# Moving the split of the hidden operands, and the operand sums, to other steps of the feed-forward rounds

## The chip, the core and the metric

The kernel runs on one core of one Trainium2 chip. The metric is device time in microseconds (us); lower is better. All operands are fp32. TensorE multiplies them as fp32r, a reduced format, in three products (high x high, high x low, low x high), so every operand is split beforehand: ScalarE casts it to its high part, and VectorE subtracts that from the original to get the low part.

## The reference, cut to what matters

```python
def swiglu(h, w_in, w_out):
    gu = h @ w_in
    gate, up = gu[..., :D_FF], gu[..., D_FF:]
    return (jax.nn.silu(gate) * up) @ w_out

h = h + 0.5 * swiglu(rmsnorm(h, ffn1_norm), ffn1_w_in, ffn1_w_out)   # D 2048, D_FF 5632, 256 tokens
...                                                                  # pooling and gated linear attention
h = h + 0.5 * swiglu(rmsnorm(h, ffn2_norm), ffn2_w_in, ffn2_w_out)
...                                                                  # two attention layers
```

Only the two feed-forward blocks (ffn1, ffn2) are touched by the change.

## The kernel before, in words

**Stages.** Each feed-forward block is cut into three thirds of the hidden columns, and each third into two stages: `ffnX_in0`, `ffnX_out0`, `ffnX_in1`, `ffnX_out1`, `ffnX_in2`, `ffnX_out2`. An `in` stage (kind `ffn_in`) multiplies the 256 tokens by two slices of `w_in` (gate and up) and makes hidden values, 256 columns per step `k`; an `out` stage (kind `ffn_out`) multiplies those by `w_out`. The hidden values have to be turned (columns onto partitions) before the `out` stage can use them as operand.

**Rounds.** `s.rounds` lists the rounds of a stage. A narrow round (`round_`, `wide` is None) handles one `k` in eight chunks `c` of weights. A wide round (`wide_round`) handles two `k` at once, in eight steps `c` of two weight units each (unit `i` = 2c and 2c + 1). In steps c = 2 and c = 5 (`SEVEN`) the block product is done with seven products instead of eight, which needs sums of weight tiles (GpSimd, `weight_sums`, L1382; split by `weight_sums_hi` and `weight_sums_lo`) and, once per stage, sums of operand tiles (VectorE, `operand_sums`, L2170; cast on ScalarE by `operand_sums_hi`, L1799; low part by `operand_sums_lo`, L2183). In `in0` the rounds are k = 0, k = 1 (narrow), then wide 1, 2, 3; in `in1` wide 0 to 3; in `in2` wide 0, 1, then k = 4, k = 5; `out0` and `out1` have wide 0, 1; `out2` is narrow.

**Order.** Each engine runs a list that is written out by hand, and takes it strictly in order; semaphores tie the lists together. Weights land in `raw` (eight places), ScalarE casts unit i to `whi` (`wide_hi`, L1784; place i modulo 4, so it waits until TensorE has used unit i - 4), VectorE subtracts to `wlo` (`wide_lo`, L2154), and TensorE waits for `lo_done` of the unit before it multiplies. So the splits run at most four units ahead of TensorE.

**The way of the hidden values.** VectorE makes them in `hid` and turns 32x32 blocks into `hidq` (in `finish_wide`, L2214, which stands in step c = 2 of the next wide round, or in `evacuate`, L2082, for a narrow one). SyncE stores `hidq` to DRAM in four DMAs per k (`store_hidden`, L1265) and loads it back in another order into `hidf` with one (`move_hidden`, L1273); the issues stand in SyncE's list between the loads of weights, in a wide round at i = 12 (both stores) and i = 15 (both moves). Then ScalarE casts `hidf` into the high operand (`hidden_hi`, L1689, two casts per k, behind a wait for the move) and VectorE makes the low one (`hidden_lo`, L2033). `hidden_behind` (L355) and `halves_behind` (L363) say which k is handled in which round. Before the change, `hidden_hi` and `hidden_lo` of the two k of the wide round before stand in step c = 5 of a wide round, behind the splits of units 10 and 11 and of the weight sums:

```python
if c == 5:
    for s_, k_ in halves_behind(s, wide):
        hidden_hi(s_, k_, k_ % 2)
    if s.name[-3:] == "in0" and wide == 1:
        for k_ in range(2):
            hidden_hi(s, k_, k_)
```

There are eight such pairs in each block: wide 2 and 3 of `in0`, wide 0 of `out0`, wide 1, 2, 3 of `in1`, wide 0 of `out1`, wide 1 of `in2`. The k = 0 and k = 1 of `in0` are handled in c = 5 of its wide 1. The operand sums of `in0` are spread over chunks 4 to 7 of its k = 1.

Of the kernel before, what the change touches and what calls it, by code (L numbers as in the profile page):

```python
# [42 lines left out]
CH = 8  # L43
# [81 lines left out]
def build(nc, A, out, upto=None):  # L125
    ctx = ExitStack()
    with ctx:
# [226 lines left out]

        def hidden_behind(s, k, u, peeled, behind):  # L355

            if s.kind == "ffn_in":
                return (s, 4, 0) if k == 5 and behind == 1 else None
            if s.kind == "ffn_out" and peeled and k < behind:
                return s.hid_of, s.hid_of.n - behind + k, (s.hid_of.n - behind + k) % 2  # L360
            return None
# [1272 lines left out]
        def _(act):  # L1634
# [191 lines left out]
            def wide_round(s, wide):  # L1826

                n = wides.index((s.name, wide))
                for c in range(2, CH):
                    wide_hi(s, wide, 2 * c)  # L1830
                    if c == CH - 1:
                        act.wait_ge(p_full, n + 1)
                        if n:
                            act.wait_ge(parts_added, n)
                        act.copy(parts_out[:, 0, :], bank[4][:, :]).then_inc(p1_out, 1)
                    wide_hi(s, wide, 2 * c + 1)
                    if c in SEVEN:
                        weight_sums_hi(s, wide, SEVEN.index(c))
                    if c == 3:
                        if s.kind == "ffn_out" and wide == 0:  # L1840
                            operand_sums_hi(s, 1)
                        if s.kind == "ffn_in" and wide == 3:
                            operand_sums_hi(after(s, 2 * wide)[0], 0)
                    if c == 5:
                        for s_, k_ in halves_behind(s, wide):
                            hidden_hi(s_, k_, k_ % 2)
                        if s.name[-3:] == "in0" and wide == 1:
                            for k_ in range(2):
                                hidden_hi(s, k_, k_)

            def placed(s, k, t):

# [49 lines left out]
            for n, s in enumerate(stages):  # L1902
                nxt = stages[n + 1] if n + 1 < len(stages) else None

                def second_half(k, u):
                    peeled = isinstance(k, int)
                    for c in range(4, CH):
                        if s is s0 and peeled and k == 0:
                            x_split_hi(c)
                        split_hi(s, k, c, 1 if s.kind == "ple" or s.tiles == 12 else 2)  # L1910
                        for b in s.mid.get(c - 2, []) if peeled and k == 0 and s.kind != "ple" else []:
                            operand_hi(s, b, u)
                        if s.kind == "ple" and c == 4:
                            ple_out(s, 0)
                            act.wait_ge(sem("mean_var_done"), 1 if s.name == "ple0" else 2)
                            act.activation(std, mv[:, :, 1], ACT.Sqrt, bias=lneps_c).then_inc(sem("ln_root_done"), 1)
                        if s.kind == "ple" and c == 6:
                            ple_out(s, 1)
                        if s is s0 and peeled and k == 0 and c == CH - 1:
                            x_squares(0)  # L1920
                        if s.name[-3:] == "in0" and k == 1 and c >= 6:
                            operand_sums_hi(s, c - 6)
                        if peeled:
                            beside_act(act, s.name, k, c - 4)
                    for b in batches_of(s, k, peeled):
                        operand_hi(s, b, u)
                    if s.kind == "ln_out" and k == 1:
                        p_split_hi(s)
                    made = hidden_behind(s, k, u, peeled, 1)
                    if made:  # L1930
                        hidden_hi(*made)

                def round_(k, u):
                    peeled = isinstance(k, int)
                    if s.kind == "ln_out" and k == 2:
                        act.preload_act_table_set("sqrt_and_others")
                        if s.name == "a_out":
                            act.wait_ge(sem("norm_columns_in"), 16)
                    second_half(k, u)
                    following = after(s, k)  # L1940
                    if following and following[2] is not None:
                        begin_wide(following[0], following[2], (s, k, None))
                        return
                    if following:
                        first_half(following[0], following[1], peeled)
                    if peeled and k == 0 and s.name in NORMED:
                        root(NORMED.index(s.name))
                    if s.kind != "ple":
                        evacuate(s, k, u)
                    if s.name == "mix_pool" and k == 0:  # L1950
                        act.wait_ge(sem("pool_in"), 80)
                        for g in range(0, 4, 2):
                            ins = act.copy(ae["band_exact"][:, g:g + 2, :, :], ae["band"][:, g:g + 2, :, :])
                        ins.then_inc(sem("band_cast"), 1)
# [19 lines left out]
        def _(dve):  # L1974
# [271 lines left out]
            def wide_round(s, wide):  # L2246

                before = ahead_of(s, 2 * wide)
                for c in range(2, CH):
# [6 lines left out]
                    if c == 2 and before[2] is not None:  # L2256
                        finish_wide(before[0], before[2])
                    if c == 3:
                        if s.kind == "ffn_out" and wide == 0:
                            operand_sums(s, 1)  # L2260
                        if s.kind == "ffn_in" and wide == 3:
                            operand_sums(after(s, 2 * wide)[0], 0)
                    if c == 4:
                        if s.kind == "ffn_out" and wide == 0:
                            operand_sums_lo(s, 1)
                        if s.kind == "ffn_in" and wide == 3:
                            operand_sums_lo(after(s, 2 * wide)[0], 0)
                    if c == 5:
                        for s_, k_ in halves_behind(s, wide):
                            hidden_lo(s_, k_, k_ % 2)  # L2270
                        if s.name[-3:] == "in0" and wide == 1:
                            for k_ in range(2):
                                hidden_lo(s, k_, k_)

            PLE, GATES = ("ple0", "ple1"), ("gate0", "gate1")

# [57 lines left out]
            for n, s in enumerate(stages):  # L2334
# [4 lines left out]
                def round_(k, u):  # L2339
                    peeled = isinstance(k, int)  # L2340
# [7 lines left out]
                    for c in range(4, CH):  # L2348
# [3 lines left out]
                            split_lo(s, k, c, 1 if s.kind == "ple" or s.tiles == 12 else 2)  # L2352
                        for b in s.mid.get(c - 2, []) if peeled and k == 0 and s.kind != "ple" else []:
                            operand_lo(s, b, u)
                        if s.name[-3:] == "in0" and k == 1 and c < 6:
                            operand_sums(s, c - 4)
                        if s.name[-3:] == "in0" and k == 1 and c == CH - 1:
                            for i in range(2):
                                operand_sums_lo(s, i)
                        if s.kind == "gate" and k and c in (5, 6):  # L2360
                            scale_or_shift(s, k, c - 5)
                        if s.kind == "ple" and c == 7:
# [7 lines left out]
                    made = hidden_behind(s, k, u, peeled, 1)  # L2370
                    if made:
                        hidden_lo(*made)
                    following = after(s, k)
                    if following and following[2] is not None:
                        begin_wide(following[0], following[2], (s, k, None))
# [60 lines left out]
```

## Time and profile before

| what | value |
|---|---|
| median of 3 runs | 2670.87 us (2670.21 to 2671.24) |
| the profiled execution, its own time | 2671.24 us |
| its span, first to last instruction | 2669.5 us |
| TensorE (PE) busy | 2657.8 us |
| VectorE (DVE) busy | 1893.8 us |
| ScalarE (ACT) busy | 1393.3 us |
| GpSimd (POOL) busy | 420.4 us |
| HBM traffic over the span | 206 GB/s |

PE is TensorE's matmuls, PEld its weight loads, SPq SyncE's issues of DMAs. Times in the trace count from the first instruction. ffn1 lies at about 8 to 665 us, ffn2 at about 1020 to 1675 us. A wide round lasts 42.2 us. In a timeline row the bracket at the end tells how long the engine sat idle just before and what ended that idle time.

### The profile page before, as it was taken

Reading aid. Unit: us, or ns where it says so; the run is one execution under the profiler, and the core shown is the slowest. Engines: PE = TensorE matmul, PEld = TensorE weight load, DVE = VectorE, ACT = ScalarE, POOL = GpSimd, SP = SyncE. Lnnn points to the kernel's source line nnn. Section 1 sums busy time; section 2 is a strip of 40 time slices with the busy share of each in tenths; the row PEclk is TensorE's granted clock in tenths of the full one; section 3 lists DMA queues with packets and bytes.
Section 4 is the critical chain, followed back from the end, with each engine's and each line's share of the span. In section 5 each row is a group of like instructions: output and inputs, shape, how many; then the busy total and the mean of one; then the engine's idle time right before and its main releaser. Section 6 shows DMA issues by size and latency. Waiting matters only on the chain.

```text
span 2669.5 us, 32827 instructions
## 1 busy us (share of the span) xinstructions
PE 2657.8 (100%) x12038; PEld 2192.9 (82%) x12038; DVE 1893.8 (71%) x2308; ACT 1393.3 (52%) x1836; POOL 420.4 (16%) x272
## 2 busy tenths in 40 slices
PE   9999999999999999999999999999999999999999
PEld 7888888888888788888888888887888888888887
DVE  7888888876645466788888886758565576566566
ACT  6555555454544445555455454555554464675463
POOL 1333332330000001333343330030000000020000
PEclk9999999999999999999999999999999999999999
DMA  9767677667745466666576667755467576546754
GB/s 305 230 198 235 196 229 224 204 220 243 255 144 173 146 218 212 214 227 218 183 245 207 215 213 232 247 190 158 135 188 255 167 234 213 176 143 206 239 181 135
DMA packets 348577, 550.91 MB, mean 206 GB/s; under 512 B 40992, under 2 KB 120096, under 8 KB 347648
## 3 DMA queue, kind: packets, MB, share of 16 engines
q1 hardware_dynamic: 346624, 539.90, 63.3%
q0 software_dynamic: 1648, 8.86, 1.0%
q8 instruction: 96, 1.57, 0.2%
q14 instruction: 65, 0.53, 0.1%
q10 hardware_dynamic: 144, 0.04, 0.0%
HBM read 525.59 MB, written 23.07 MB: 206 GB/s over the span
## 4 chain that ended last, share of the span: by engine, by line
PE 97%; POOL 1%; DMA 1%; SPq 0%; ACT 0%; DVE 0%; issue 0%; ACTq 0%; DVEq 0%
PE bank L1500 17%; PE bank L1502 17%; PE bank L1501 17%; PE bank L1567 14%; PE bank L1568 14%; PE bank L1569 14%; POOL rope_b L947 1%; DMA raw<-in_ffn_w_in_dram 1%; PE bank L1459 1%; PE bank L889 0%; PE bank L1137 0%; PE bank L873 0%; PE bank L1117 0%; PE bank L571 0%; PE bank L843 0%
## 5 line engine op out<-in xcount | busy, mean ns | idle before, releaser
L1998 DVE TENSOR_TENSOR wlo<-raw,whi 128x1024 fp32r<-128x1024 f32 (+3 forms) x559 | 642.1, 1158 | 542.8 <-ACT whi L1649 537.9
L1649 ACT CAST whi<-raw 128x1024 fp32r<-128x1024 f32 (+3 forms) x559 | 548.8, 990 | 649.5 <-PE bank L1502 623.5
L2158 DVE TENSOR_TENSOR wlo<-raw,whi 128x1024 fp32r<-128x1024 f32 (+1 forms) x416 | 552.4, 1360 | 129.4 <-ACT whi L1789 126.8
L1789 ACT CAST whi<-raw 128x1024 fp32r<-128x1024 f32 (+1 forms) x416 | 411.3, 998 | 414.3 <-PE bank L1569 408.3
L1500 PE MATMUL bank<-whi,p_hi 128*128 128x512 f32 x1184 | 465.6, 393 | 3.0 <-DVE wlo L1998 3.0
L1502 PE MATMUL bank<-whi,p_lo 128*128 128x512 f32 x1184 | 461.1, 389 | 0.0
L1501 PE MATMUL bank<-wlo,p_hi 128*128 128x512 f32 x1184 | 460.9, 389 | 0.0
L1500 PE MATMUL bank<-whi,q_hi 128*128 128x512 f32 x864 | 340.6, 394 | 0.5 <-DVE wlo L1998 0.5
L1502 PE MATMUL bank<-whi,q_lo 128*128 128x512 f32 x864 | 336.6, 390 | 0.0
L1501 PE MATMUL bank<-wlo,q_hi 128*128 128x512 f32 x864 | 336.3, 389 | 0.0
L1392 POOL TENSOR_TENSOR w_sums<-raw 128x512 f32<-128x512 f32 x52 | 89.0, 1712 | 1141.5 <-DMA raw<-in_ffn_w_in_dram 619.1
L1500 PEld LDWEIGHTS bank<-whi,p_hi 128*128 128x128 f32 x1184 | 222.4, 188 | 52.5 <-issue 5.7
L1567 PE MATMUL bank<-whi,p_hi 128*128 128x512 f32 x676 | 263.6, 390 | 0.0
L1567 PE MATMUL bank<-whi,q_hi 128*128 128x512 f32 x676 | 263.6, 390 | 0.0
L1568 PE MATMUL bank<-wlo,q_hi 128*128 128x512 f32 x676 | 263.1, 389 | 0.0
L1568 PE MATMUL bank<-wlo,p_hi 128*128 128x512 f32 x676 | 263.1, 389 | 0.0
L1569 PE MATMUL bank<-whi,p_lo 128*128 128x512 f32 x676 | 263.0, 389 | 0.0
L1569 PE MATMUL bank<-whi,q_lo 128*128 128x512 f32 x676 | 263.0, 389 | 0.0
L1502 PEld LDWEIGHTS bank<-whi,p_lo 128*128 128x128 f32 x1184 | 222.2, 188 | 46.6
L1501 PEld LDWEIGHTS bank<-wlo,p_hi 128*128 128x128 f32 x1184 | 222.4, 188 | 45.5 <-issue 0.2
L1500 PEld LDWEIGHTS bank<-whi,q_hi 128*128 128x128 f32 x864 | 162.2, 188 | 34.7 <-issue 2.0
L1502 PEld LDWEIGHTS bank<-whi,q_lo 128*128 128x128 f32 x864 | 162.2, 188 | 34.2
(382 smaller groups left out, 3294.2 us busy)
## 6 DMA issues: line engine op xcount, KB each, us to landing
raw<-in_ffn_w_in_dram SPq DMA_DIRECT2D x704, 256.0 KB, 3.7
raw<-in_ffn_w_out_dram SPq DMA_DIRECT2D x320, 256.0 KB, 3.8
raw<-in_w_in_a_dram SPq DMA_DIRECT2D x192, 256.0 KB, 3.2
raw<-in_w_in_mix_dram SPq DMA_DIRECT2D x128, 256.0 KB, 3.1
raw<-in_w_ple_gate_dram SPq DMA_DIRECT2D x128, 256.0 KB, 3.7
raw<-in_w_in_b_dram SPq DMA_DIRECT2D x128, 256.0 KB, 3.1
raw<-in_w_out_mix_dram SPq DMA_DIRECT2D x64, 256.0 KB, 3.3
raw<-in_w_o_a_dram SPq DMA_DIRECT2D x64, 256.0 KB, 3.7
```

What stands on the lines that cost most here:

```text
L947: ins = eng.tensor_tensor(dst, x, f, ALU.mult)
L1392: pool.tensor_tensor(w_sums[:, 0, :], raw[:, a_, 0, :], b12, ALU.add)
L1500: pe.matmul(o, xht, wh, start=(kt == t_first), stop=False)
L1501: pe.matmul(o, xht, wl, start=False, stop=False)
L1502: ins = pe.matmul(o, xlt, wh, start=False, stop=(kt == t_last))
L1567: pe.matmul(o, xh, wh, start=start, stop=False)
L1568: pe.matmul(o, xh, wl, start=False, stop=False)
L1569: return pe.matmul(o, xl, wh, start=False, stop=stop)
L1649: act.copy(whi[:, c % SPLIT, 0:n, 0:w], raw[:, c, 0:n, 0:w]).then_inc(hi_done, 1)
L1789: act.copy(whi[:, i % SPLIT, 0:n, :], raw[:, i % CH, 0:n, :]).then_inc(hi_done, 1)
L1998: dve.tensor_tensor(wlo[:, c % SPLIT, 0:n, 0:w], raw[:, c, 0:n, 0:w], whi[:, c % SPLIT, 0:n, 0:w].bitcast(F32), ALU.subtract).then_inc(lo_ ...
L2158: dve.tensor_tensor(wlo[:, i % SPLIT, 0:n, :], raw[:, i % CH, 0:n, :], whi[:, i % SPLIT, 0:n, :].bitcast(F32), ALU.subtract).then_inc(lo_d ...
```

## The change

1. `hidden_hi` and `hidden_lo` for the pairs of `halves_behind` stand in step c = 4 of the wide round instead of c = 5, on both engines. SyncE's list is the same: stores at i = 12, moves at i = 15.
2. In `in0`, k = 0 is split at the end of the second half of round k = 1 (through `hidden_behind`, with behind = 1) instead of in c = 5 of wide 1; k = 1 is split in c = 3 of wide 1.
3. In `in0`, the operand sums with their casts and low parts stand all together at the end of round k = 1, after that `hidden_hi` and `hidden_lo`, ahead of `begin_wide` (which starts with `wide_hi` and `wide_lo` of unit 0).
4. `hidden_behind` gives the same answers as before for every other round, and for SyncE (behind = 2) in all of them.

```diff
         def hidden_behind(s, k, u, peeled, behind):
-            if s.kind == "ffn_in":
-                return (s, 4, 0) if k == 5 and behind == 1 else None
+            if s.kind == "ffn_in" and k >= behind and s.rounds[-1][1] is None and k == 4:
+                return None
+            if s.kind == "ffn_in" and k == 5 and behind == 2:
+                return None
+            if s.kind == "ffn_in" and not (peeled and k < behind):
+                return s, k - behind, (u - behind) % 2
...
# ScalarE, wide_round
                     if c == 3:
+                        if s.name[-3:] == "in0" and wide == 1:
+                            hidden_hi(s, 1, 1)
...
-                    if c == 5:
+                    if c == 4:
                         for s_, k_ in halves_behind(s, wide):
                             hidden_hi(s_, k_, k_ % 2)
-                        if s.name[-3:] == "in0" and wide == 1:
-                            for k_ in range(2):
-                                hidden_hi(s, k_, k_)
...
# ScalarE, second_half and round_
-                        if s.name[-3:] == "in0" and k == 1 and c >= 6:
-                            operand_sums_hi(s, c - 6)
...
                     second_half(k, u)
+                    if s.name[-3:] == "in0" and k == 1:
+                        for i in range(2):
+                            operand_sums_hi(s, i)
...
# VectorE, wide_round
                     if c == 3:
+                        if s.name[-3:] == "in0" and wide == 1:
+                            hidden_lo(s, 1, 1)
...
-                    if c == 5:
                         for s_, k_ in halves_behind(s, wide):
                             hidden_lo(s_, k_, k_ % 2)
-                        if s.name[-3:] == "in0" and wide == 1:
-                            for k_ in range(2):
-                                hidden_lo(s, k_, k_)
...
# VectorE, round_
-                        if s.name[-3:] == "in0" and k == 1 and c < 6:
-                            operand_sums(s, c - 4)
-                        if s.name[-3:] == "in0" and k == 1 and c == CH - 1:
-                            for i in range(2):
-                                operand_sums_lo(s, i)
...
                     if made:
                         hidden_lo(*made)
+                    if s.name[-3:] == "in0" and k == 1:
+                        for i in range(2):
+                            operand_sums(s, i)
+                        for i in range(2):
+                            operand_sums_lo(s, i)
```

On VectorE the loop over `halves_behind` so falls into the `if c == 4:` that stands above it.

## Rows read from the trace of the kernel before

**Rows 1.** The page: busy time, slices, and the chain that ended last.

```profile
PE 2657.8 (100%) x12038; PEld 2192.9 (82%) x12038; DVE 1893.8 (71%) x2308; ACT 1393.3 (52%) x1836; POOL 420.4 (16%) x272
PEclk9999999999999999999999999999999999999999
PE 97%; POOL 1%; DMA 1%; SPq 0%; ACT 0%; DVE 0%; issue 0%; ACTq 0%; DVEq 0%
```

**Rows 2.** PE's waits: who waited for whom, us in all, times, longest.

```profile
PE bank L1500 <- DVE wlo L1998: 3.5, 4, 1.8
```

**Rows 3.** Timeline of SyncE, wide 2 of ffn1_in0: start us, us, what.

```profile
109.34 4.66 SPq L1270 DMA_DIRECT2D hidden_squares<-hidq  x8
...
116.90 0.90 SPq L1276 DMA_DIRECT2D hidf<-hidden_squares  x2
```

**Rows 4.** Timeline of ScalarE in the same round: units 8 and 9, hidden, then 12.

```profile
110.02 2.01 ACT L1789 CAST whi<-raw 128x1024 fp32r<-128x1024 f32 x2 [0.31 <-PE bank L1569]
...
122.20 1.39 ACT L1693 CAST q_hi<-hidf 128x256 fp32r<-128x256 f32 x4 [0.63 <-DMA hidf<-hidden_squares]
123.50 2.00 ACT L1789 CAST whi<-raw 128x1024 fp32r<-128x1024 f32 x2
```

**Rows 5.** Timeline of PE: first matmul of unit 10 in three of the 16 rounds.

```profile
124.04 0.39 PE L1567 MATMUL bank<-whi,p_hi 128*128 128x512 f32 x1
...
208.87 0.39 PE L1567 MATMUL bank<-whi,q_hi 128*128 128x512 f32 x1
...
1599.12 0.39 PE L1567 MATMUL bank<-whi,q_hi 128*128 128x512 f32 x1
```

**Rows 6.** Timeline of ScalarE: first hidden cast in the latter two of them.

```profile
208.47 1.39 ACT L1693 CAST q_hi<-hidf 128x256 fp32r<-128x256 f32 x4 [2.46 <-DMA hidf<-hidden_squares]
...
1597.02 0.41 ACT L1693 CAST p_hi<-hidf 128x256 fp32r<-128x256 f32 x1 [0.37 <-DMA hidf<-hidden_squares]
```

**Rows 7.** Timeline of VectorE: a low part, one `operand_sums` (first, last), hidden low parts.

```profile
45.60 1.22 DVE L1998 TENSOR_TENSOR wlo<-raw,whi 128x1024 fp32r<-128x1024 f32 x1
46.74 0.69 DVE L2175 TENSOR_TENSOR parts_out<-p_hi,p_lo 128x512 f32<-128x512 f32 x1
...
48.31 0.29 DVE L2181 TENSOR_TENSOR x_sums<-parts_out,x_sums 128x128 f32<-128x128 f32 x1
...
123.23 1.42 DVE L2039 TENSOR_TENSOR q_lo<-hidf,q_hi 128x256 fp32r<-128x256 f32 x4
```

**Rows 8.** Timeline of PE: start-up, longest stall, unit 0 of wide 1 in both in0.

```profile
2.34 6.20 PE L1510 MATMUL bank<-sg 128*128 128x256 f32 x14 [2.34 <-DVE sg L2326]
...
32.08 0.47 PE L1500 MATMUL bank<-whi,p_hi 128*128 128x512 f32 x1 [1.75 <-DVE wlo L1998]
...
55.36 0.39 PE L1567 MATMUL bank<-whi,p_hi 128*128 128x512 f32 x1
...
1065.60 0.39 PE L1567 MATMUL bank<-whi,q_hi 128*128 128x512 f32 x1
```

**Rows 9.** SyncE: the moves for k = 0 of ffn1_in0 (47.41 us) and of ffn2_in0.

```profile
47.41 0.33 SPq L1276 DMA_DIRECT2D hidf<-hidden_squares  x1
...
DMA to landing us min/median/max: 2.6/2.6/2.6
...
DMA to landing us min/median/max: 4.2/4.2/4.2
```

**Rows 10.** L2181 of `operand_sums`, by tile: duration ns min/median/max, first and last start.

```profile
L2181 DVE TENSOR_TENSOR h_sums<-parts_out,h_sums x8: 1264/1264/1266, 156.0 to 1462.1; 128x128 f32<-128x128 f32 x8
```

**Rows 11.** Timeline of POOL: first of four weight sums, ffn1_in0, a later round, ffn2_in0.

```profile
51.62 1.60 POOL L1392 TENSOR_TENSOR w_sums<-raw 128x512 f32<-128x512 f32 x1 [18.94 <-DMA raw<-in_ffn_w_in_dram]
...
155.77 1.35 POOL L1392 TENSOR_TENSOR w_sums<-raw 128x512 f32<-128x512 f32 x1 [16.17 <-PE bank L1569]
...
1059.67 1.49 POOL L1392 TENSOR_TENSOR w_sums<-raw 128x512 f32<-128x512 f32 x1 [423.01 <-DMA raw<-in_ffn_w_in_dram]
```

**Rows 12.** PE by line and form: busy us, mean ns of one.

```profile
L571 PE MATMUL bank<-pooled,wpool 128*128 128x256 f32 x32 | 7.6, 379 | 0.0
```

## The prediction

> **What bounds the kernel now.** I read the page first. PE is busy for 2657.8 of 2669.5 us, and 97% of the chain that ended last is PE [rows 1]: all that PE ever idles is 11.7 us, 0.44% of the time. Then the waits of PE alone: on VectorE's low parts it waits 3.5 us in the whole program [rows 2]. So ScalarE, VectorE, SyncE and the turned hidden values are hidden today, and a change of order can win next to nothing; it can only lose, where it makes a split late. What has to be read is how much room each moved piece has, from the timelines of the engines around it.
>
> One wide round, wide 2 of ffn1_in0, shows it. SyncE begins the eight stores at 109.34, is through with them at 114.00, issues six loads of weights and only then the two moves, at 116.90 [rows 3]. ScalarE casts units 8 and 9 from 110.02 to 112.03. The hidden casts, which today come after units 10, 11 and the weight sums, begin at 122.20, after an idle time that the move ends [rows 4]: even in step c = 5 the move lands just as it is asked for. PE begins unit 10 at 124.04 [rows 5].
>
> **The change part by part.** The sum is made against the profiled execution, 2671.24 us with 1.8 us around its span; the median of the runs is 0.37 us lower.
>
> *(a) Hidden splits from c = 5 to c = 4, 16 rounds (8 in each block).* Nothing is added, but behind the moved wait stand the casts of units 10, 11, the weight sums and 12 on ScalarE, and their low parts on VectorE, and PE needs unit 10. What SyncE does is unchanged, since its stores wait for the turned values and its loads for low parts up to unit 7, both ahead of c = 4. So ScalarE, free at 112.03, blocks until the move lands at about 122.18, and only then come: four hidden casts until the next cast starts, 1.30 (123.50 - 122.20) [rows 4]; the cast of unit 10, 1.05; its low part 1.22 [rows 7]; 0.1 for two hand-overs between engines; and about 0.1 that the first matmul after a stall takes longer (0.47 against 0.39) [rows 5, 8]. Together 3.8 us from the first hidden cast to unit 10 in full flow. The hidden low parts on VectorE (1.42 for four, [rows 7]) run beside the cast of unit 10 and end with it, so they add nothing.
> In this round that is 122.20 + 3.8 = 126.0 against 124.04: 1.9 us of stall. In the other rounds the room differs: from the first hidden cast to unit 10 it is 1.84 us here, the least is 0.40 (208.47 to 208.87, out0 of ffn1), the last is 2.10 (1597.02 to 1599.12) [rows 4, 5, 6]; over the 16 rounds it adds up to 35.1 us, 2.19 each, the most being 2.96. So each round stalls, by 0.8 to 3.4 us, and the 16 lose 16 x 3.8 - 35.1 = 25.7 us. I round this to **25 us**, as in some rounds the room was read behind small delays that stay. Nothing further is late: from unit 10 to unit 12 PE has 21 matmuls to start, at the 0.227 us from one start to the next 4.8 us, and ScalarE makes unit 11, the sums and unit 12 in 0.6 + 1.05 + 1.05 + 1.05 = 3.8.
> Bounds: the moves could land sooner, as a stalled kernel has issued fewer loads beside them; one 256 KB transfer behind another in a full queue lands 0.67 us later, so one less is 0.67 x 16 = 11 us, giving 14. From above I allow 3 us.
>
> *(b) The end of round k = 1 of in0, twice.* A chain that goes to and fro between the two engines now stands ahead of unit 0 of wide 1: hidden casts of k = 0, low parts, two operand sums, their casts, then unit 0. It starts when the move has landed: 47.41 + 2.6 = 50.0 in ffn1 [rows 9]. Two hidden casts 0.7, two low parts 0.7 (half of 1.42), two operand sums of 1.86 each (46.74 to 48.60) [rows 7], the second sums' cast 0.6, the cast of unit 0 1.05, its low part 1.22, hand-overs 0.05: 8.0 us, so PE could start unit 0 at 58.0 and does at 55.36 today [rows 8]: 2.6 us. In ffn2 the move lands at 1053.86 + 4.2 = 1058.1 [rows 9], plus 8.0 is 1066.1 against 1065.60 [rows 8]: 0.5 us.
> But POOL makes its four weight sums just then, from 51.62 and from 1059.67 [rows 11]. The last instruction of `operand_sums` that started at 156.01 beside POOL's of 155.77 to 157.12 took 1.264 us, all eight of that kind did, while alone it takes 0.29 [rows 7, 10, 11]. In the chain, four POOL instructions can each hold back one of VectorE's short ones: 4 x 0.97 = 3.9 us each time. That makes 6.5 and 4.4 us, **10.9 us** together. Bounds: 3.1 without POOL, about 13.7 with POOL's own 1.35 us [rows 11] for each hold (5.3 twice).
> The Trainium skill (SBUF — State Buffer, Who interferes with whom) says that two SBUF inputs make VectorE contend with GpSimd for a port pair that is locked for a whole instruction. By that rule a hold could last a whole POOL instruction, which is the upper bound above; the trace's holds were 0.97.
>
> *(c) Hidden k = 1 in c = 3 of wide 1: nothing.* SyncE puts its move at i = 12, three places earlier than the others', and alone, so that it lands about 7 us ahead of them in the round; the next unit to be cast, 8, is due 5.4 us ahead of unit 10. Against (a) that is a gain of over 1.5 us in room, and the chain is shorter, as two casts instead of four stand in it (0.7 less); with a room of 2.2 and a chain of 3.8 in (a), 3.8 us are there for 3.1. If that cover were gone it would be another (a), 2 us twice.
>
> *(d) What is taken away.* Step c = 5 becomes lighter, and the second half of k = 1 too. PE can have lost little in c = 5: of its 3.5 us of waits on low parts in the whole program [rows 2] half is one stall at start-up (1.75 at 32.08 [rows 8]). At most 0.5 us comes back, and (b) already starts from PE's own time, so I count 0.
>
> *(e) TensorE's clock.* The granted clock is full in every slice [rows 1]; the 1.75 us stall at 32.08 did not lower it [rows 8]. But the 14 warm-up matmuls take 6.20 us, 443 ns each, where 32 of the same form later take 7.6, 238 each [rows 8, 12]: the lower level, 1.2 GHz, after idling. Here PE would idle about 6.5 and 4.4 us, longer than any stall of before. A fall as long as the first would cost 6.2 / 2 = 3.1 us. Between 0 (as after 1.75 us) and 6.2 (both), I take one, **3.1 us**, since 6.5 is much nearer to an engine at rest than to 1.75.
> The Trainium skill (TensorE: Matmul & The Clock Gate, What's actually happening) says that the throttled state is the default and that sustained activity releases it. It would have the long stall fall to 1.2 GHz and leave the stops of (a) in doubt; this case's trace shows only the rise at the start.
>
> Sum: 25 + 10.9 + 3.1 = 39 us, 2671.24 + 39 = 2710.2, less 0.37 for the median: **2710 us**, 1.5% slower.
>
> **The rivals.**
> *R1, less of each.* VectorE's short instructions slip in between POOL's and the clock stays: 39 - 7.8 - 3.1 = 28, 2699 us. Or the moves land 0.67 sooner: 2699 too. For it: nothing but that no row has a chain of short ones beside POOL.
> *R2, the clock falls in stops of (a) as well.* The longest of these is 3.4 us, the median under 2. Each fall costs 3.1; two more make 2716. For it: 18 stops instead of one. Against: 1.75 did nothing.
> *R3, the transfer is hidden anyway: no change.* This needs the move to have landed before ScalarE wants it, or at least 0.8 to 3.4 us sooner than today, in all 16 rounds. A move issued alone lands in 2.6 us [rows 9], one of these takes 5.3; with 2.6 the stalls of (a) would nearly vanish, and (b)'s 3 to 11 us stay: 2674 to 2682. Against: the loads ahead of it in SyncE's list are the same.
> *R4, faster.* Earlier hidden operands and a lighter c = 5 keep the splits further ahead of PE. The mechanism is an unseen slowing of PE by late splits; its price is all of PE's idle time less the 2.3 us of start-up, 9.4 us, giving 2661.5. It decides only if the moves land within 0.1 us of unit 9's cast at 112.03, ten us before they do.
>
> **How the numbers follow.** Forecast 0.60 (its own range 2703 to 2717), R1 0.22, R2 0.08, R3 0.07 (0.04 of it within 0.2%), R4 0.03. The range 2690 to 2718 leaves out R3, R4 and a part of R2. A difference under 0.2%, 5.3 us, counts as no change here. Slower 0.93, same 0.04, faster 0.03.
>
> **What the new profile would show.** (a) PE stalls of 0.8 to 3.4 us ahead of unit 10 in 16 rounds, released by VectorE's low part, with ScalarE idle some 10 us ahead of the hidden casts, ended by the move; PE's waits on low parts of wide rounds grow from almost none to above 20 us. (b) PE's two longest stalls at unit 0 of wide 1 of both in0, and VectorE's operand sums there at about 1.2 us for some of the short ones. (c) no stall at unit 8 of these rounds. (e) a slice with less than the full clock near 60 us. I am wrong if SyncE issues or lands the moves much sooner than 7 us before unit 10, or if units 10 are ready although ScalarE waited.

## The result and the profile after

The changed kernel takes **2715.74 us** (median of 4 runs, 2710.43 to 2722.16), the kernel before 2670.55 (4 runs, 2670.21 to 2671.24): **1.017 times the time, 95% interval 1.0146 to 1.0194**, so slower by 45 us. The forecast was 2710 within 2690 to 2718. The profiled execution took 2716.71 us, span 2715.0 against 2669.5.

First the page of the changed kernel, beside [rows 1], and PE's waits, beside [rows 2] (engine, line, what it waited for: us in all, times, longest).

```profile
span 2715.0 us, 32827 instructions
PE 2671.9 (98%) x12038; PEld 2196.8 (81%) x12038; DVE 1887.4 (70%) x2308; ACT 1388.4 (51%) x1836; POOL 403.5 (15%) x272
PEclk9999999999999999999999999999999999999999
PE 85%; DVE 5%; DMA 4%; SPq 3%; ACT 2%; issue 1%; ACTq 0%; DVEq 0%
...
PE bank L1571 <- DVE wlo L2162: 31.3, 18, 7.0
PE bank L1504 <- DVE wlo L2002: 3.9, 5, 1.9
```

No engine has much more to do. The new row is the first of PE's waits: 31.3 us in 18 stops on low parts in wide rounds, where there were none in [rows 2]. PE's share of the chain that ended last falls from 97% to 85%, and the rest of it now runs through ScalarE, VectorE, SyncE's queue and the moves. PE's busy time has grown by 14.1 us at the same number of instructions: part of its matmuls ran at a lower clock (8.0 us of it, by the table below), and the first ones behind each stop took longer. The 40 slices show a full clock everywhere, as one is 68 us long.

The round that the prediction followed, wide 2 of ffn1_in0. SyncE and ScalarE (start us, us, what), beside [rows 3, 4]:

```profile
118.84 3.76 SPq L1274 DMA_DIRECT2D hidden_squares<-hidq  x8
122.70 3.51 SPq L1356 DMA_DIRECT2D raw<-in_ffn_w_in_dram  x6
126.26 0.93 SPq L1280 DMA_DIRECT2D hidf<-hidden_squares  x2
...
119.52 2.01 ACT L1793 CAST whi<-raw 128x1024 fp32r<-128x1024 f32 x2 [0.30 <-PE bank L1573]
131.58 0.71 ACT L1697 CAST q_hi<-hidf 128x256 fp32r<-128x256 f32 x2 [10.05 <-DMA hidf<-hidden_squares]
132.62 0.71 ACT L1697 CAST q_hi<-hidf 128x256 fp32r<-128x256 f32 x2 [0.32 <-DMA hidf<-hidden_squares]
133.24 1.56 ACT L1793 CAST whi<-raw 128x1024 fp32r<-128x1024 f32 x2
...
134.31 1.83 DVE L2162 TENSOR_TENSOR wlo<-raw,whi 128x1024 fp32r<-128x1024 f32 x2 [0.18 <-ACT whi L1793]
```

And PE there (the last entry is the idle time and what ended it), beside the first row of [rows 5]:

```profile
133.32 0.39 PE L1573 MATMUL bank<-whi,p_lo 128*128 128x512 f32 x1
135.59 0.50 PE L1571 MATMUL bank<-whi,p_hi 128*128 128x512 f32 x1 [1.88 <-DVE wlo L2162]
136.23 0.63 PE L1573 MATMUL bank<-whi,p_lo 128*128 128x512 f32 x1
136.66 0.63 PE L1571 MATMUL bank<-whi,p_hi 128*128 128x512 f32 x1
```

SyncE's list is the same as in [rows 3], six loads between stores and moves, and all of it 9.4 us later, by the stop at unit 0 of wide 1 that is shown further down. ScalarE is through with units 8 and 9 at 121.53 and then idles 10.05 us for the move, with unit 10 behind that wait. Its cast of unit 10 begins at 133.24, and PE starts unit 10 at 135.59, 4.0 us behind the first hidden cast: the chain of 3.8, here with 0.32 us in it in which the third cast waited for the second move (132.62). In the other fifteen rounds it took 3.63 to 3.74 us. PE's last start was 133.32, so the step is 2.27 us instead of 0.227. From 136.23 the matmuls follow each other every 0.427 us instead of every 0.227: the stop has cost the clock as well.

The end of k = 1 of ffn1_in0. ScalarE and VectorE:

```profile
49.91 0.71 ACT L1697 CAST q_hi<-hidf 128x256 fp32r<-128x256 f32 x2 [5.22 <-DMA hidf<-hidden_squares]
...
52.91 1.37 DVE L2185 TENSOR_TENSOR x_sums<-parts_out,x_sums 128x128 f32<-128x128 f32 x1
54.20 1.77 DVE L2179 TENSOR_TENSOR parts_out<-p_hi,p_lo 128x512 f32<-128x512 f32 x1
56.01 1.23 DVE L2182 TENSOR_TENSOR x_sums<-parts_out 128x128 f32<-128x128 f32 x1
57.16 0.28 DVE L2183 TENSOR_TENSOR x_sums<-parts_out 128x128 f32<-128x128 f32 x1
57.48 1.23 DVE L2184 TENSOR_TENSOR x_sums<-x_sums,parts_out 128x128 f32<-128x128 f32 x1
58.75 0.29 DVE L2185 TENSOR_TENSOR x_sums<-parts_out,x_sums 128x128 f32<-128x128 f32 x1
...
59.07 0.62 ACT L1807 CAST x_sums_hi<-x_sums 128x512 fp32r<-128x512 f32 x1 [4.13 <-DVE x_sums L2185]
60.66 2.36 DVE L2162 TENSOR_TENSOR wlo<-raw,whi 128x1024 fp32r<-128x1024 f32 x2 [0.25 <-ACT whi L1793]
```

POOL there, beside [rows 11], and PE at unit 0 of wide 1 of both `in0`, beside the last two of [rows 8]:

```profile
52.85 1.28 POOL L1396 TENSOR_TENSOR w_sums<-raw 128x512 f32<-128x512 f32 x1 [20.44 <-DMA raw<-in_ffn_w_in_dram]
57.17 1.39 POOL L1401 TENSOR_TENSOR w_sums<-w_sums,raw 128x512 f32<-128x512 f32 x1
...
62.04 0.76 PE L1571 MATMUL bank<-whi,p_hi 128*128 128x512 f32 x1 [7.00 <-DVE wlo L2162]
1097.13 0.77 PE L1571 MATMUL bank<-whi,q_hi 128*128 128x512 f32 x1 [3.87 <-DVE wlo L2162]
```

The move landed at 49.9, as forecast (50.0), and the chain took 12.1 us to unit 0 (forecast 8.0 + 3.9 = 11.9). Three of VectorE's 128x128 sums took 1.23 to 1.37 instead of 0.29, and the 128x512 sum 1.77 instead of 0.68: 4.05 us in four holds. In ffn2 four holds came to 4.02. A held sum ended 0.15 us behind POOL's instruction that was under way when it began (54.28 behind 54.13, 58.71 behind 58.56 in the rows above): it was held for what was left of that instruction.

Stretches of the changed kernel with a low granted clock (us, busy us of PE with its instructions, PEld, DVE, ACT, POOL, clock, DMA share, GB/s):

```profile
57.60:67.80 10.20, 5.76 (x14) 4.54 (x15) 9.46 (x16) 5.34 (x8) 0.96 (x1) 0.50 0.39 114
136.00:139.50 3.50, 3.50 (x10) 2.71 (x9) 3.50 (x5) 3.50 (x4) 0.00 (x0) 0.51 0.79 228
487.60:491.10 3.50, 3.50 (x10) 2.68 (x10) 3.50 (x4) 3.13 (x4) 0.00 (x0) 0.51 0.87 246
1095.20:1102.10 6.90, 4.97 (x12) 3.98 (x13) 6.34 (x9) 4.08 (x6) 0.00 (x0) 0.51 0.49 151
```

Half the clock is the 1.2 GHz level. It fell in both stops at unit 0 of wide 1 and in two of the sixteen stops of step c = 4.

**Where the 45.5 us of span went.** PE has the same matmuls in the same order in both kernels, so each step from one start to the next can be set against the same step of before:

| | us | forecast |
|---|---|---|
| 16 stops ahead of unit 10 (0.38 to 2.91 us: 23.0), with the slower first matmuls behind them (1.65) | 24.7 | 25 |
| 2 stops at unit 0 of wide 1 (7.16 and 4.03) | 11.2 | 10.9 |
| steps at the low clock | 8.0 | 3.1 |
| all other steps, gains and losses together | 1.6 | 0 |
| sum | 45.5 | 39 |

### The profile page after: what moved, and what is told of

It reads as the page before. It is cut to its first block, busy times and chain, and to the rows that moved or that the text cites. A ratio compares the mean times of both kernels' runs of the same rounds, so it can differ in the third digit from the quotient of the medians.

```text
span 2715.0 us, 32827 instructions
## 1 busy us (share of the span) xinstructions
PE 2671.9 (98%) x12038; PEld 2196.8 (81%) x12038; DVE 1887.4 (70%) x2308; ACT 1388.4 (51%) x1836; POOL 403.5 (15%) x272
## 4 chain that ended last, share of the span: by engine, by line
PE 85%; DVE 5%; DMA 4%; SPq 3%; ACT 2%; issue 1%; ACTq 0%; DVEq 0%
PE bank L1504 17%; PE bank L1506 17%; PE bank L1505 17%; PE bank L1571 10%; PE bank L1573 10%; PE bank L1572 10%; DMA hidf<-hidden_squares 3%; DVE wlo L2162 2%; SPq L1356 1%; SPq L1274 1%; ACT whi L1793 1%; DVE hid L2230 1%; DVE w_sums_lo L2172 1%; DVE hidq L2235 1%; PE bank L1463 1%
## 5 line engine op out<-in xcount | busy, mean ns | idle before, releaser
L2162 DVE TENSOR_TENSOR wlo<-raw,whi 128x1024 fp32r<-128x1024 f32 (+1 forms) x416 | 535.3, 1322 | 114.8 <-ACT whi L1793 112.2
```

Source lines behind the costliest of these rows:

```text
L2162: dve.tensor_tensor(wlo[:, i % SPLIT, 0:n, :], raw[:, i % CH, 0:n, :], whi[:, i % SPLIT, 0:n, :].bitcast(F32), ALU.subtract).then_inc(lo_d ...
```

## Experiments

Each was timed side by side with the kernel before on the same chip. That took 2671.15 us (7 runs) beside the two halves, the kernel with POOL held back and the one with the filler matmuls; 2671.12 (22 runs) beside the first half with the moves at i = 13, the kernel without the trip, the one with the sums back and the one with only the casts of the sums moved; 2670.57 (21 runs) beside the other three. Times of single stops and of low clock are those of the profiled execution. "Stops" are PE's steps set against those of before, as in the table.

**One half of the change each.** The first kernel is the one before, with only the splits of `halves_behind` moved:

```diff
-                    if c == 5:
+                    if c == 4:
                         for s_, k_ in halves_behind(s, wide):
                             hidden_hi(s_, k_, k_ % 2)
+                    if c == 5:
                         if s.name[-3:] == "in0" and wide == 1:
```

(and the same with `hidden_lo` on VectorE).

> The kernel before with one part alone: the hidden splits of the 16 pairs stand in step c = 4 instead of c = 5; in0 is as before. Theory (the move lands too late for c = 4, ScalarE blocks, unit 10 is late): 16 stalls of PE ahead of unit 10, about 23 us in all as in the changed kernel, 1 to 2 us more for the first matmuls after them, and 0 to 4 us where TensorE's clock falls in a stop: 2695 to 2700 us. Rival (the in0 part carries the loss, c = 4 costs little): under 2680 us.

Measured: 2701.17 us (2696.89 to 2702.81), 1.0107 (1.009 to 1.0124). PE's wait on low parts in wide rounds:

```profile
PE bank L1567 <- DVE wlo L2159: 23.5, 16, 3.6
```

Sixteen stops cost 26.1 us and 1.65 behind them, two falls of the clock 3.1. So the moved splits alone carry 30 of the 45 us, and 27.8 of these without any fall: the term of 25 is right within 3 us. The time came out 1.2 us above the expected range. The clock's 3.1 is within the 0 to 4 that were expected; it was the stops that were larger, 26.1 instead of 23. The places where the moves land against unit 10 differ by that much from one execution to the next.

The second is the changed kernel with both `halves_behind` loops back in c = 5, so that only the order in `in0` is new:

```diff
-                    if c == 4:
+                    if c == 5:
                         for s_, k_ in halves_behind(s, wide):
```

> The changed kernel with the 16 pairs put back to c = 5, so that only the edits of in0 are left (k = 0 split and the operand sums at the end of round k = 1, k = 1 split in c = 3 of wide 1). Theory: two stalls ahead of unit 0 of wide 1, 7.2 and 4.0 us, less 0.5 us taken back, and the clock falls in both, 3.0 and 2.6 us: 2685 to 2688 us. Rival without the clock: 2681 to 2682. No stall at unit 8 or 10 of wide 1, which says that the split of k = 1 in c = 3 is free; if it is not, 2 us more twice.

Measured: 2687.25 us (2686.08 to 2687.99), 1.006 (1.0045 to 1.0075).

```profile
PE bank L1571 <- DVE wlo L2162: 11.0, 2, 6.9
```

Two stops of 7.09 and 4.21 us, 5.6 us at the low clock, none at units 8 or 10. The time is within what was expected and above the 2682 of the rival without the clock. Hidden k = 1 in c = 3 costs nothing, as step (c) had it. The halves add up: 30.0 + 16.1 = 46.1 us, against 45.2 for both.

**Is it where the move lands?** If the wait for the move is the cause of the sixteen stops, an earlier issue removes them and leaves everything else. In `load_wide`, first on the changed kernel, then on the first kernel above:

```diff
-                            if i == 15:
+                            if i == 13:
                                 move_hidden(s_, k_, k_ % 2)
```

> The changed kernel with SyncE's two moves at i = 13 instead of i = 15 and nothing else. If the two parts of the loss are independent, the 16 stalls at unit 10 go as in e9 (2670.85 us) and those of in0 stay as in e2_in0_only (2687.25 us): 2686 to 2689 us. If the in0 part gets better too, because SyncE's order matters there: under 2683.

Measured: 2688.09 us (2684.85 to 2689.07), 1.0061 (1.0046 to 1.0077). All sixteen stops are gone; those at unit 0 stay (12.4 us), and so does their low clock (5.3). The time is as expected if the two parts of the loss are independent.

> The kernel before with the 16 pairs split in c = 4 (as e1_splits_c4) and, new, SyncE issues their two moves at i = 13 instead of i = 15, so four loads of weights fewer stand ahead of them. Theory (the landing of the move decides, the place c = 4 is free by itself): the moves land 1.6 to 4 us sooner against unit 10, so the 16 stalls go from 25 us in e1 to 0 to 8, and no clock falls there: 2671 to 2679 us. Rival (the extra casts in front of unit 10 are what costs): 2695 or more as in e1.

Measured: 2670.85 us (2670.09 to 2671.82, 10 runs), 0.9998 (0.9989 to 1.0008): 30 us back, nothing against before. SyncE, ScalarE and PE's wait in it:

```profile
114.88 0.90 SPq L1276 DMA_DIRECT2D hidf<-hidden_squares  x2
119.43 0.71 ACT L1693 CAST q_hi<-hidf 128x256 fp32r<-128x256 f32 x2 [8.07 <-DMA hidf<-hidden_squares]
121.38 0.71 ACT L1693 CAST q_hi<-hidf 128x256 fp32r<-128x256 f32 x2 [1.24 <-DMA hidf<-hidden_squares]
...
124.36 0.50 PE L1567 MATMUL bank<-whi,p_hi 128*128 128x512 f32 x1 [0.81 <-DVE wlo L2159]
...
PE bank L1567 <- DVE wlo L2159: 0.8, 1, 0.8
```

With four loads fewer ahead of it, the first move is there 4.55 us after its issue instead of 5.30, and 2.8 us earlier than in [rows 4] (119.43 against 122.20; the whole round runs 0.7 us earlier here). Unit 10, however, stands behind the casts of the second move, and that one is there only at 121.38, 6.0 us after its issue. Against the time at which PE wants unit 10, it gained 0.85 us in this round and 2.8 on the mean of the sixteen, where the stops of the first kernel were 1.63 on the mean. So it is this round, the one that gained least, that keeps a stop: 0.97 of 2.52. The longest, 3.75, is gone but for 0.3. ScalarE still idles 8.07 us at that wait, and it costs nothing: not the idle time counts but when unit 10's low part comes.

**Do the values need to be late at all?** The changed kernel without the trip through DRAM:

```diff
-                act.wait_ge(hid_moved[u], moved_by(s, k, u))
+                act.wait_ge(hid_turned, s.turned0 + k + 1)
...
-hidf[:, u, :, j, :, :]
+hidq[:, u, :, j, :, :]
...
             def store_hidden(s, k, u):
+                return
...
             def move_hidden(s, k, u):
+                return
```

> The changed kernel without the trip through DRAM: SyncE neither stores nor moves the turned hidden values, and ScalarE and VectorE take them from hidq as soon as they are turned. What is computed from them is therefore in another order than the reference's, and 704 KB x 16 of transfers are left out; the splits, their places and sizes are those of the changed kernel. Theory (all the loss is waiting for the move): no stall of PE at unit 10, and at the end of round k = 1 the chain starts 5 us sooner and ends before PE is through with k = 1: 2670 to 2672 us. Rival (the splits themselves in their new places cost): 2690 or more.

Measured: 2680.15 us (2678.2 to 2682.44, 5 runs), 1.0035 (1.0022 to 1.0047). The expectation missed by some 9 us. The half on unit 10 was right: no stop there. But at unit 0 of wide 1 stops of 3.70 and 2.99 us stayed, with 3.2 us at the low clock. (This kernel leaves out the stores as well as the moves, 44 times 512 KB or 22.5 MB, twice what the expectation says; so it doesn't tell the wait for the move from the traffic.) VectorE's sums in it, and PE's wait:

```profile
49.77 1.27 DVE L2182 TENSOR_TENSOR x_sums<-parts_out 128x128 f32<-128x128 f32 x1
50.97 1.37 DVE L2183 TENSOR_TENSOR x_sums<-parts_out 128x128 f32<-128x128 f32 x1
52.37 1.33 DVE L2184 TENSOR_TENSOR x_sums<-x_sums,parts_out 128x128 f32<-128x128 f32 x1
53.74 1.32 DVE L2185 TENSOR_TENSOR x_sums<-parts_out,x_sums 128x128 f32<-128x128 f32 x1
...
PE bank L1571 <- DVE wlo L2162: 6.4, 2, 3.5
```

The chain at the end of k = 1 has two reasons to be late: the wait for the move, and its own length. Without the move it is late all the same: it starts behind VectorE's own low parts of the round, and all four sums of one half now fall beside POOL, 1.27 to 1.37 us each instead of 0.29.

**The operand sums alone.** The changed kernel with `operand_sums`, their casts and low parts back in chunks 4 to 7 of k = 1, so that only k = 0's hidden split stands at the end of the round; then the same with the moves at i = 13:

```diff
+                        if s.name[-3:] == "in0" and k == 1 and c >= 6:
+                            operand_sums_hi(s, c - 6)
...
-                    if s.name[-3:] == "in0" and k == 1:
-                        for i in range(2):
-                            operand_sums_hi(s, i)
```

(and the same for `operand_sums` and `operand_sums_lo` on VectorE).

> The changed kernel with the operand sums of in0 back in the chunks of k = 1; the split of k = 0 stays at the end of the round. Theory (the long chain of sums after the move is what makes unit 0 of wide 1 late, not the wait for the move itself): the chain is 4.3 us shorter and not beside POOL, so no stall at unit 0 in ffn2 and under 1 us in ffn1, no low clock at either: 15 to 17 us less than the changed kernel, near e1: 2697 to 2703 us. Rival (the wait for the move of k = 0 is enough): stalls of over 2 us stay, 2705 or more.

Measured: 2699.57 us (2696.31 to 2704.24), 1.0108 (1.0094 to 1.0121). The stops at unit 0 are 0 in ffn1 and 0.76 us in ffn2 (the other way round from what was expected), from 7.16 and 4.03, and the clock doesn't fall there. The wait for the move of k = 0 is still in this kernel; so by itself it costs 0.76 us, and the rest takes the chain of sums behind it.

> The changed kernel with the moves at i = 13 and the operand sums of in0 back in the chunks of k = 1; the hidden splits keep the places of the change (c = 4, and k = 0 at the end of round k = 1, k = 1 in c = 3). If the two mended terms are the whole loss: within 1 us of e9 plus the 0.8 us at unit 0 of ffn2_in0 seen in e6_sums_back, 2670 to 2673 us. If something else of the change costs: over 2675.

Measured: 2672.74 us (2671.12 to 2674.82, 10 runs), 1.0007 (0.9998 to 1.0016): one stop of 0.76 us in all. With the splits moved as in the change, the time can't be told from that of before once the moves are two units earlier and the sums stay in their chunks. By the medians 2.2 us are left; the profiled execution, at 2671.12 the fastest, does not show where.

**POOL's part.** The changed kernel, with POOL held back in `weight_sums` until VectorE's sums are through:

```diff
+                if s.name[-3:] == "in0" and wide == 1 and c == SEVEN[0]:
+                    pool.wait_ge(op_done, operand_number(s, 1))
```

> The changed kernel, with POOL's first weight sums of wide 1 in both in0 held until the operand sums are through. Theory (each of POOL's four adds holds back one short VectorE instruction by about 1 us): the stalls at unit 0 shrink from 7.2 to about 3.2 us and from 4.0 to about 0.5 us, so 7 to 8 us less, and 2 to 4 us less of low clock: about 2705 us. Rival (the instructions of the chain are slow by themselves or by their links): stalls stay at 7 and 4 us and the time at 2710 to 2722. The weight sums then come about 4 us later; they are wanted about 13 us after unit 0.

Measured: 2713.31 us (2705.49 to 2716.42), 1.0154 (1.0136 to 1.0171). The expectation, about 2705, missed: the interval and that of the changed kernel (1.0146 to 1.0194) overlap, and the time lies where the rival had it. VectorE, POOL and PE in it:

```profile
54.77 0.29 DVE L2187 TENSOR_TENSOR x_sums<-parts_out,x_sums 128x128 f32<-128x128 f32 x1
56.53 1.26 POOL L1398 TENSOR_TENSOR w_sums<-raw 128x512 f32<-128x512 f32 x1 [23.99 <-DVE x_sums_lo L2193]
56.70 4.39 DVE L2164 TENSOR_TENSOR wlo<-raw,whi 128x1024 fp32r<-128x1024 f32 x2 [0.26 <-ACT whi L1795]
59.02 0.76 PE L1573 MATMUL bank<-whi,p_hi 128*128 128x512 f32 x1 [4.64 <-DVE wlo L2164]
```

The stops are not as the rival had them, though, and the mechanism is as the prediction had it: with POOL away every short sum takes 0.29 us, the chain ends 4 us sooner (its last sum starts at 54.77 instead of 58.75), and the stops fall from 7.16 and 4.03 to 4.80 and 1.17. But the gain is 5.2 us, not the full four holds twice, since POOL now meets the low parts of units 0 and 1: 4.39 us for two, against 2.36 in the changed kernel. And this execution had five falls of the clock, some 9 us, four of them in stops of c = 4, which the edit doesn't touch. The four runs go from 2705.49 us at a mean granted clock of 0.999 to 2716.42 at 0.996, so the clock's spread hides the gain.

**The clock by itself.** The changed kernel, with PE kept busy ahead of unit 0 of wide 1 by 50 (ffn2: 26) matmuls whose results nothing reads:

```diff
+                    if s.name[-3:] == "in0" and wide == 1:
+                        if emitted[6]:
+                            pe.wait_ge(freed_s[6], emitted[6])
+                        for _ in range(FILL[s.name]):
+                            pe.matmul(bank[6][:, 0:SEQ], pair_hi[s.pair][:, 0, 0:P],
+                                      pair_hi[s.pair][:, 1, 0:SEQ], start=True, stop=True)
```

> The changed kernel with idle-time filler: ahead of unit 0 of wide 1, TensorE does 50 extra matmuls of 256 columns in ffn1_in0 (about 6 us) and 26 in ffn2_in0 (about 3.1 us) into a free bank, which nobody reads. They fit into the stalls of 7.2 and 4.0 us. Theory (the long stops themselves lower the clock, at a price of 3.0 and 2.6 us): no low clock after these two, 5 to 6 us less than the changed kernel, about 2708 us at its mean. Rival (the clock has nothing to do with it, the slow stretch is something else): time the same as the changed kernel or longer.

Measured: 2707.74 us (2704.77 to 2708.16), 1.0135 (1.012 to 1.015), against 1.017 (1.0146 to 1.0194) of the changed kernel: 8.0 us less by the medians. The intervals overlap by their edges; the slowest of the four runs, 2708.16, is below the fastest of the changed kernel, 2710.43. PE in it:

```profile
55.85 6.15 PE L1619 MATMUL bank<-p_hi 128*128 128x256 f32 x50
63.08 0.47 PE L1572 MATMUL bank<-whi,p_hi 128*128 128x512 f32 x1 [1.07 <-DVE wlo L2168]
```

Unit 0 starts as late behind the end of k = 1 as before (7.22 us of delay against 7.16; all of it lies 1 us later, by a longer stop at start-up), and yet its first matmul takes 0.47 instead of 0.76 us and the clock stays full: idling had a price beyond the idle time. In this profile the clock fell nowhere, not even in the stops of c = 4, which the filler doesn't touch. So of the 8.0 us the filler explains the 5 of the two long stops; the other 3 are what two falls in stops of c = 4 cost in the changed kernel, and that they failed to come here may be chance.

**Is there anything to win?** Two tries. The first is the kernel before, with ScalarE's casts of operand sums in c = 4 of the wide rounds instead of c = 3:

```diff
-                    if c == 3:
+                    if c == 4:
                         if s.kind == "ffn_out" and wide == 0:
                             operand_sums_hi(s, 1)
```

> A try at something faster: the kernel before, where in wide 3 of in0 and in1 and in wide 0 of out0 and out1 ScalarE casts the operand sums in c = 4, behind units 8 and 9, instead of in c = 3 ahead of them, where it waits 5.3 us for VectorE. In the trace of before unit 8 is just in time in these eight rounds and PE is 0.2 to 0.3 us late at units 8 to 10 in each. If that is all there is: 1.5 to 2 us less, 2669 us, at the edge of what can be told. If the sums' low part then comes too late for c = 5 of out0 and out1: up to 1 us more.

Measured: 2669.53 us (2668.6 to 2671.54, 11 runs), 0.9994 (0.9985 to 1.0003): 1.6 us less by the medians, as expected, and too little to be told.

The second joins it with the splits in c = 4 and the moves at i = 13.

> A try at something faster than the kernel before: splits in c = 4 with moves at i = 13 (e9) and ScalarE's casts of the operand sums in c = 4 too (e8_sum_casts_c4, 2669.53 us). What e8 gained at units 8 to 10 of eight rounds stays, e9 adds nothing: 2669 to 2670 us. If the hidden casts right behind the sums' casts make unit 10 late again: 2672 or more.

Measured: 2669.14 us (2668.46 to 2669.92, 11 runs), 0.9993 (0.9984 to 1.0002). Both intervals hold 1: no order tried here is faster than the kernel before by what can be told.

## Why the prediction was right, and where it was not

**(a), 16 rounds, 25 us: right.** It measured 24.7. The chain of 3.8 us (with 0.1 for the first matmuls) came out as such, and the stops ran from 0.38 to 2.91 us where 0.8 to 3.4 was said. That the sum is met within 1 us is partly luck: the room added up to 36.1 us in this execution and to 32.5 in that of the first half, where 35.1 had been read, and the same term came to 27.8 there. The alternative cause, a heavier step c = 4, is excluded: with the moves issued earlier and c = 4 as heavy, the stops are gone, but for one of 0.97 us in one of the two kernels.

**(b), the chain ahead of unit 0, 10.9 us: right in size.** It measured 11.2: 7.16 and 4.03 against 6.5 and 4.4, so the errors of the two cancel in part. The holds by POOL were 4.05 and 4.02 us against 3.9. Not foreseen was that the chain would be late even without its wait for the move; without the trip 6.7 us of stops remained.
The Trainium skill (SBUF — State Buffer, Who interferes with whom) says that a VectorE instruction with two SBUF inputs contends with a GpSimd instruction that reads SBUF. The traces agree: such sums took 1.2 to 1.4 us where POOL's instruction was under way when they began, and 0.29 without.

**(c), nothing: right.** No stop at unit 8; the move of k = 1 landed at 77.12, and ScalarE waited 0.10 us for it in ffn1 and not at all in ffn2.

**(d), nothing: right.** The chunks freed of the operand sums gave back 0.4 us in ffn1: from PE's last start-up stop to where unit 0 was due it took 11.02 us (43.86 to 54.88) instead of 11.40 (43.96 to 55.36). In ffn2 it was nothing.

**(e), the clock, 3.1 us: the step that failed.** It measured 8.0. I took one fall for both long stops, as long as the start's. In fact the clock fell in both, 5 us together, and in two of the stops of c = 4 as well, at about 1.5 each: PE made 8 starts or so in 3.5 us at 0.427 instead of 0.227. That is R2's mechanism at half R2's price. The row of before that argued against it (1.75 us at 32.08 without a fall, [rows 8]) was one case, and my chance for R2 rested on it. The sign named for (e), a slice with less than the full clock near 60 us, did not show either: the stretch from 57.60 to 67.80 is too short to show in a slice of 68 us.

What one stop costs in clock can't be told from its length alone. Over the thirteen profiles of this study, with a stop taken as what a step between two starts of PE has beyond 0.227 us and the first 9 us left out, the clock fell in 1 of 89 stops from 0.7 to 2 us, in 12 of 21 from 2 to 4, and in 7 of 7 above 4. One of 3.75 us kept it. It is in the first kernel; PE's row there, and the stretch behind it beside one of the same kernel in which the clock had fallen:

```profile
218.22 0.47 PE L1567 MATMUL bank<-whi,q_hi 128*128 128x512 f32 x1 [3.59 <-DVE wlo L2159]
...
218.00:222.00 4.00, 3.78 (x17) 3.14 (x18) 4.00 (x6) 4.00 (x5) 0.00 (x0) 1.00 0.67 188
126.50:131.00 4.50, 4.37 (x12) 3.52 (x13) 4.50 (x6) 4.07 (x5) 0.00 (x0) 0.63 0.69 224
```

The Trainium skill (TensorE: Matmul & The Clock Gate, What's actually happening) says that the throttled state is the default and that activity releases it. By that a long stop would bring the lower clock back, and the trace agrees (0.50 and 0.51 in the stretches of both). Which of the shorter ones fall stays open here: no run varies one stop's length or place alone.

This also explains the spread, in part. The changed kernel's runs lie 12 us apart at mean granted clocks of 0.995 to 0.997, the kernel with the filler matmuls 3.4, the kernel before 1.0. In the changed kernel the two runs with the higher clock, 0.997, are the two shortest (2710.43 and 2713.4).

**The sum.** 25 + 10.9 + 3.1 = 39 became 24.7 + 11.2 + 8.0 + 1.6 = 45.5. Of the 6.5 us by which it was short, 4.9 are the clock's; the 1.6 of all other steps stay unexplained. **The rivals:** R1 fell, since neither the holds nor the clock were less, and the moves landed 5.7 us after their issue on the mean of the sixteen rounds in both kernels. R2 named the right mechanism, falls in stops of (a), and its 2716 is nearer to 2715.74 than the 2710 of the forecast; but that is luck, as its two falls cost 3 us and not 6.2, and what makes up for it is the second long stop and the 1.6. R3 (hidden anyway) fell in this kernel, and the runs with i = 13 show its condition: with the moves landing some 3 us sooner against unit 10, on the mean, the stops of (a) vanish but for one. R4 (faster) fell, for PE's idle time had nothing to give.

## What to carry to other kernels

- An engine whose list is in order passes on the lateness of one wait to all that stands behind it. Before moving a wait ahead of work, read when its releaser comes (here the move's landing) and how much room the next unit had; sixteen such rooms, added up, gave that part of the loss within 1 us in the changed kernel and within 3 in the kernel with that half alone.
- If a consumer is to go earlier, its producer has to go with it: here the place of the DMAs in SyncE's list was worth 30 us to the moved splits, and the two together were worth nothing over leaving both.
- A stop of TensorE is to be priced with its own length and a share for the clock, here about 1.6 us for a fall behind a short stop and 2 to 3 behind a long one; a chain of short VectorE operations with two SBUF inputs is best spread over earlier steps, as in the kernel before (16 us here); holding GpSimd back instead gave nothing that could be told, as it then met the next operations.

## What was not expected of the hardware

- The clock fell in stops of only 2.0 and 2.15 us, and not in one of 3.75. Filling 6.15 us of the longest wait with matmuls, and 3.27 of the other, kept it at 1.00 there at the same delay of the awaited unit, worth some 5 of the 8.0 us by which the median fell.
- Each of GpSimd's four sums held back exactly one two-input sum of VectorE, in both blocks, by 0.94 to 1.11 us, until 0.15 us behind its own end for the short ones. A sum of VectorE that began 0.01 us ahead of GpSimd's (57.16 against 57.17) took its 0.28. Keeping GpSimd back moved part of that to the next operation that it met.
- The first of the two 256 KB moves back from DRAM landed 5.7 us after its issue behind six weight loads, on the mean of the sixteen rounds, and 4.3 behind two. Those issued by themselves at the end of k = 1 took 2.6 and 4.2 ([rows 9]).
